# A hybrid decoder layer on one core: RWKV values centred before the recurrence, fewer products in the attention scores, routing done tile by tile, and a new order of the front steps

## The chip, the cores and the metric

One core of one Trainium2 chip runs the whole kernel. The time is device microseconds (us) of one execution, the median of three runs; the profile comes from one further execution. TensorE (PE in the rows) does matrix products and transposes into eight PSUM banks, VectorE (DVE) and ScalarE (ACT) work element by element, GpSimd (POOL) does a few helper steps, and SyncE (SP) issues nearly all DMAs in the order in which they are written.

## The reference, cut to what matters

A layer for 256 tokens of width 1024, all in float32. Two mixers run side by side on one projection of the normed input. The first is a sparse attention (eight heads, three branches of scores: compressed, selected, window). The second is RWKV-7 with eight heads of 64:

```
state = state * w_t + (state @ a_t) b_t^T + v_t k_t^T          # per head, 64 x 64
y_t   = state @ r_t
y     = (y - mean(y)) * rsqrt(var(y) + eps) * ln_w + ln_b       # mean and var over the 64 of a head
y     = y + sum(r * k * r_k) * v                                # the bonus
out   = y * g                                                   # the gate
```

The index of `y` inside a head is the index of `v`, and nothing in the recurrence mixes those indices, so taking the head's mean off `v` before the recurrence takes it off `y` as well. The bonus uses `v` as it is. After the mixers come an output projection with residual, a cross attention over 256 memory tokens, and a mixture of experts: the four best of 32 experts for each token, softmax weights over those four, two matrices per expert with a clamped SwiGLU between them, and the weighted sum added to the residual.

## The kernel before, in words

The tokens are two tiles of 128. The front projects with 256-column weight jobs through three slots, and each load waits until the job three places earlier has been used. RWKV runs in four chunks of 64 tokens: products inside a chunk, the inverse of a triangular matrix in 15 product steps (`inv` 0 to 14), then a short recurrence over the chunks (`chunk`: U from the state, and the state's growth `ds`). Its buffers lie in `ring`, 96 KB per partition, which later receives the expert weights. So the first expert piece is loaded only after `rwkv_out` has come twice, once for each token tile.

The middle of the front is a list of steps, `ORDER`, worked out ahead and written out by hand. Each engine walks the same list and does its own part of each step, in order; semaphores are the only tie between engines. The list interleaves four kinds of work: key and value projections of the cross attention (`xk`, `xv`), the attention units (`score`, `exp`, `coef`, `turnp`, `pv`), the compressed branch (`cmp`...), and RWKV (`tok`, `parts`, `g3`, `inv`, `akv`, `z`, `qt`, `chunk`, `y`, `ymean`, `yvar`). `tile()` hands PSUM banks 0 to 6 out in turn, so a step on PE also waits until the engine that reads the tile seven places earlier has freed its bank. `CROSS` is a second list of that kind for the cross attention.

Steps that the change touches: `tok` 3 transposes the values, and ACT copies them out. `chunk` c computes U and, in the same step, `ds`, whose products of K with V and of B with U alternate per head (L633, L634) behind the wait for U. `ymean` is a product of `y` with a block of 1/64 (L667) and a subtraction on DVE (L1364); then ACT squares, PE averages the squares (L674), ACT takes the inverse root, and DVE finishes in seven operations per tile: a product, four scale-and-shift (L1371), the bonus (L1375), the gate (L1376). `keep_busy` issues products whose result nobody reads (L353). The output projection's first halves (attention rows) need no RWKV, its second halves wait for `rwkv_out`.

After the cross attention, the router's logits are made while the last output projection finishes. `turn_rows` (L914) transposes the residual into token rows `h`. DVE then picks the four best of each token (both tiles together), PE counts places with triangular and full ones (L942 to L947), DVE makes rank and selection (`choose`, L1495), and PE gathers the first pair of experts' tokens (`gather`, L955). DVE scales them (`fill_slots`, L1589) and the expert loop starts (`hidden`, L998; second matrix L1032).

The expert weights stream through `ring` in six pieces of 2 MB per expert, each loaded over the piece of the expert before as soon as PE has used it. The first pieces of six later experts are loaded ahead into buffers of the front.

Of the kernel before, what the change touches and what calls it, by code (L numbers as in the profile page):

```python
# [12 lines left out]
P = 128  # L13
F32 = mybir.dt.float32
I32 = mybir.dt.int32
ALU = mybir.AluOpType
# [4 lines left out]
T = 256  # L21
# [74 lines left out]
def build(nc, a, out):  # L96

    ctx = ExitStack()
    with ctx:
# [75 lines left out]
        YC = [view(ring, 9216 + 512 * tt, 512) for tt in range(TT)]  # L175
        SQ = view(ring, 13312, 512)
# [92 lines left out]
        def matrix(q, tt, p):  # L269
# [4 lines left out]
        ORDER = [('xk', 0), ('cmpin',), ('xk', 1), ('kxn', 0), ('xkn', 0), ('tok', 0), ('parts', 0), ('xkn', 1),  # L274
                 ('kxn', 1), ('xk', 2), ('parts', 1), ('g3',), ('xk', 3), ('xkn', 2), ('inv', 0), ('kxn', 2),
                 ('inv', 1), ('xkn', 3), ('cmp',), ('cmph',), ('xv', 0), ('score', 0), ('score', 1), ('cmpout',),
                 ('kcn',), ('exp', 0), ('exp', 1), ('xv', 1), ('gates',), ('coef', 0), ('cmpsc',), ('xv', 2),
                 ('turnp', 0), ('turnc', 0), ('coef', 1), ('inv', 2), ('tok', 3), ('inv', 3), ('kxn', 3), ('pv', 0),
                 ('turnp', 1), ('turnc', 1), ('inv', 4), ('score', 2), ('inv', 5), ('xv', 3), ('inv', 6), ('exp', 2),
                 ('score', 3), ('inv', 7), ('exp', 3), ('coef', 2), ('pv', 1), ('akv',), ('inv', 8), ('turnp', 2),  # L280
                 ('coef', 3), ('score', 4), ('turnp', 3), ('exp', 4), ('inv', 9), ('exp', 5), ('score', 5), ('pv', 2),
                 ('pv', 3), ('inv', 10), ('coef', 4), ('coef', 5), ('xv', 4), ('inv', 11), ('turnp', 4), ('tok', 1),
                 ('inv', 12), ('inv', 13), ('turnp', 5), ('score', 6), ('exp', 6), ('pv', 4), ('score', 7),
                 ('inv', 14), ('exp', 7), ('xv', 5), ('coef', 6), ('z',), ('coef', 7), ('tok', 2), ('qt',), ('pv', 5),
                 ('chunk', 0), ('xv', 6), ('chunk', 1), ('turnp', 6), ('y', 0), ('pv', 6), ('turnp', 7), ('chunk', 2),
                 ('pv', 7), ('chunk', 3), ('ymean', 0), ('y', 1), ('xv', 7), ('ymean', 1), ('yvar', 0), ('yvar', 1)]

        CROSS = [('project', 0), ('project', 1), ('norm', 0), ('score', 0), ('score', 1), ('prob', 0), ('project', 2),
                 ('prob', 1), ('norm', 1), ('project', 3), ('norm', 2), ('turn', 0), ('turn', 1), ('score', 2),
                 ('score', 3), ('prob', 2), ('score', 4), ('score', 5), ('prob', 3), ('pv', 0), ('prob', 4),  # L290
                 ('norm', 3), ('turn', 2), ('turn', 3), ('turn', 4), ('score', 6), ('prob', 5), ('score', 7),
                 ('pv', 1), ('prob', 6), ('prob', 7), ('turn', 5), ('xo', 0), ('pv', 2), ('turn', 6), ('turn', 7),
# [3 lines left out]
        TOKS = [0, 3, 1, 2]  # L296
# [10 lines left out]
        def _(pe):  # L307
# [198 lines left out]
            def tok_step(kind):  # L506
                pe.wait_ge(sem("rwkv_ready"), 1)
                for tt in range(TT):
                    t = tile("tok", kind, tt, freed=("tok", TOKS.index(kind) * 2 + tt + 1))
# [74 lines left out]
            def akv_step():  # L584
                pe.wait_ge(sem("tok"), 4)
# [25 lines left out]
            def chunk_step(c):  # L611
# [12 lines left out]
                if c < 3:  # L624
                    pe.wait_ge(sem("tok"), 8)
                    t = tile("ds", c, freed=("state", c + 1))
                    for p in range(4):
                        for q in range(2):
                            cols = slice((2 * p + q) * HD, (2 * p + q + 1) * HD)
                            o = t[64 * q:64 * q + 64, p * HD:(p + 1) * HD]  # L630
                            if p == 0:
                                pe.wait_ge(sem("u"), 2 * c + q + 1)
                            pe.matmul(o, tokK[rows, tt, cols], tokV[rows, tt, cols], start=True, stop=False)  # L633
                            mm = pe.matmul(o, tokB[rows, tt, cols], U[rows, matrix(q, tt, p), :],  # L634
                                           start=False, stop=True)
                    mm.then_inc(sem("tile_ready"), 1)
# [27 lines left out]
            def ymean_step(tt):  # L664
                pe.wait_ge(sem("y"), 2 * tt + 2)
                t = tile("ymean", tt, freed=("y_centred", tt + 1))
                pe.matmul(t, blk64[:, :], Y[tt], start=True, stop=True).then_inc(sem("tile_ready"), 1)  # L667

            def yvar_step(tt):
                if tt:  # L670
                    keep_busy(4)
                pe.wait_ge(sem("y_squared"), tt + 1)
                t = tile("yvar", tt, freed=("y_rs", tt + 1))
                pe.matmul(t, blk64[:, :], SQ, start=True, stop=True).then_inc(sem("tile_ready"), 1)  # L674
# [40 lines left out]
            def score_step(u):  # L715
# [7 lines left out]
                for b, keys in enumerate((ksT, kwT)):  # L723
# [1560 lines left out]
```

## Time and profile before

| | us |
|---|---|
| median of three runs (1260.03 to 1260.55) | 1260.43 |
| the profiled execution | 1261.0 |
| its span, first to last instruction | 1259.3 |

| engine | busy us | share of the span |
|---|---|---|
| PE | 1219.6 | 97% |
| PE weight loads | 613.0 | 49% |
| DVE | 362.1 | 29% |
| ACT | 190.3 | 15% |
| POOL | 55.3 | 4% |

Busy shares are averages over stages with different limits, so the stages have to be read one at a time. Times in the views count from the first instruction. In the views a group of instructions of one line is merged to one row with its count; one float32 product is two MATMUL records. "idle before <-releaser" says how long the engine stood still before a row and what ended that. The granted clock is 1.00 for 2.4 GHz.

### The profile page before, as it was taken

What the parts mean: (1) busy time and instruction counts of PE and PEld (TensorE: products, weight loads), DVE (VectorE), ACT (ScalarE), POOL (GpSimd) and SP (SyncE); (2) the same over time, 40 slices, a digit from 0 to 9 for tenths busy, and PEclk for the clock granted to TensorE, in tenths of its full rate; (3) what the DMA queues carried; (4) which work ended last, traced back from release to release, by engine and by line L of the source; (5) the groups of instructions that cost most, each with busy time, mean ns of one, the idle gap of its engine ahead of it and who ended that gap; (6) DMA issues with size and microseconds to landing.
All of it is one profiled execution on the core that took longest, in us unless ns stands there. A gap on an engine that the chain in (4) does not pass through costs nothing.

```text
span 1259.3 us, 19130 instructions
## 1 busy us (share of the span) xinstructions
PE 1219.6 (97%) x7754; PEld 613.0 (49%) x7754; DVE 362.1 (29%) x853; ACT 190.3 (15%) x433; POOL 55.3 (4%) x107
## 2 busy tenths in 40 slices
PE   9999999999999999989899999999999898989898
PEld 8888888788844343323333343343433232333332
DVE  4457784414063121212112121221212121212111
ACT  2342356214110000000000001000000000000001
POOL 6210012010100000000000000000000000000000
PEclk9999999999999999999999999999999999999999
DMA  7333211395789999999999999999999999999997
GB/s 261 137 138 128 103 69 36 119 416 201 303 317 424 428 428 428 430 427 429 428 428 427 416 399 428 428 427 427 429 428 430 426 431 426 431 426 430 428 428 316
DMA packets 36343, 442.61 MB, mean 351 GB/s; under 512 B 4032, under 2 KB 4160, under 8 KB 6592
## 3 DMA queue, kind: packets, MB, share of 16 engines
q1 hardware_dynamic: 35424, 440.24, 83.7%
q10 hardware_dynamic: 864, 1.57, 0.4%
q8 instruction: 43, 0.70, 0.2%
q14 instruction: 12, 0.10, 0.0%
HBM read 440.75 MB, written 1.05 MB: 351 GB/s over the span
## 4 chain that ended last, share of the span: by engine, by line
PE 67%; DMA 30%; DVE 1%; ACT 1%; issue 0%; SPq 0%; ACTq 0%; DVEq 0%
DMA sb_ring<-in_mlp_w 30%; PE ps L998 23%; PE ps L1032 9%; PE ps L329 8%; PE ps L955 3%; PE ps L965 2%; PE ps L693 2%; PE ps L836 2%; PE ps L787 2%; PE ps L977 1%; PE ps L563 1%; PE ps L1018 1%; PE ps L342 1%; PE ps L430 1%; PE ps L413 1%; PE ps L888 1%
## 5 line engine op out<-in xcount | busy, mean ns | idle before, releaser
L998 PE MATMUL ps<-sb_ring,sb_xv 128*64 128x512 f32 x1960 | 439.7, 597 | 28.4 <-DMA sb_ring<-in_mlp_w 27.5
L998 PEld LDWEIGHTS ps<-sb_ring,sb_xv 128*64 128x64 f32 x1960 | 133.6, 137 | 309.0 <-issue 252.2
L1032 PE MATMUL ps<-sb_ring,sb_xv 128*64 128x512 f32 x1024 | 228.4, 596 | 0.0
L1614 DVE TENSOR_SCALAR sb_early<-ps 128x256 f32<-128x256 f32 x64 | 27.2, 425 | 645.3 <-PE ps L998 639.7
L1032 PEld LDWEIGHTS ps<-sb_ring,sb_xv 128*64 128x64 f32 x1024 | 71.7, 137 | 133.0 <-issue 130.8
L1654 ACT ACTIVATE sb_early<-sb_early 128x256 f32<-128x256 f32 (+2 forms) x69 | 28.2, 408 | 509.0 <-DVE sb_early L1614 506.2
L1654 ACT ACTIVATE sb_early<-ps 128x512 f32<-128x512 f32 (+2 forms) x39 | 21.1, 543 | 279.7 <-PE ps L1032 265.8
L965 PE MATMUL ps<-sb_early 64*128 64x512 f32 x248 | 61.6, 615 | 0.0
L955 PE MATMUL ps<-sb_early,sb_hnT 128*128 128x128 f32 x512 | 59.9, 275 | 0.0
L955 PEld LDWEIGHTS ps<-sb_early,sb_hnT 128*128 128x128 f32 x512 | 58.4, 192 | 0.2 <-DVE sb_early L1495 0.2
L329 PE MATMUL ps<-sb_hnT,sb_wsl 128*128 128x256 f32 x256 | 56.1, 379 | 0.0
L329 PEld LDWEIGHTS ps<-sb_hnT,sb_wsl 128*128 128x128 f32 x256 | 48.7, 190 | 7.1 <-issue 0.5
L1589 DVE TENSOR_TENSOR sb_xv<-ps,sb_xv 128x512 f32<-128x512 f32 x32 | 22.1, 691 | 54.9 <-PE ps L955 54.9
L1018 PEld LDWEIGHTS ps<-sb_ident,sb_xv 128*128 128x128 f32 x128 | 12.9, 141 | 50.9 <-issue 26.0
L977 PE MATMUL ps<-sb_early,sb_hot 32*64 32x512 f32 x256 | 35.9, 613 | 0.0
L693 PE MATMUL ps<-sb_wsl,sb_ox 128*128 128x256 f32 x128 | 31.6, 391 | 0.0
L1654 ACT ACTIVATE sb_xv<-ps 128x256 f32<-128x256 f32 x64 | 24.0, 375 | 50.0 <-PE ps L1018 50.0
L965 PEld LDWEIGHTS ps<-sb_early 64*128 64x128 f32 x248 | 21.3, 186 | 19.8 <-issue 19.8
L787 PE MATMUL ps<-sb_mixT,sb_wsl 128*128 128x256 f32 x128 | 28.1, 380 | 0.8 <-DVE sb_mixT L1376 0.8
L1018 PE MATMUL ps<-sb_ident,sb_xv 128*128 128x128 f32 x128 | 28.1, 301 | 0.5 <-DVE sb_xv L1621 0.5
L836 PE MATMUL ps<-sb_hnT,sb_wsl 128*128 128x256 f32 x128 | 28.4, 380 | 0.0
L329 PE MATMUL ps<-sb_ox,sb_wsl 128*128 128x256 f32 x128 | 28.2, 380 | 0.0
(376 smaller groups left out, 1021.7 us busy)
## 6 DMA issues: line engine op xcount, KB each, us to landing
sb_ring<-in_mlp_w SPq DMA_DIRECT2D x183, 2048.0 KB, 20.6
sb_wsl<-in_w_front SPq DMA_DIRECT2D x31, 1024.0 KB, 4.9
sb_ring<-in_mlp_w SPq DMA_DIRECT2D x5, 1024.0 KB, 21.7
sb_wsl<-in_mlp_w SPq DMA_DIRECT2D x3, 1024.0 KB, 8.9
sb_spare<-in_mlp_w SPq DMA_DIRECT2D x2, 1024.0 KB, 8.8
sb_ring<-in_mlp_w SPq DMA_DIRECT2D x4, 512.0 KB, 13.8
sb_wsl<-in_w_values SPq DMA_DIRECT2D x1, 1120.0 KB, 5.0
sb_wsl<-in_w_front ACTq DMA_DIRECT2D x4, 256.0 KB, 7.2
```

Of the source, the lines that this page charges most:

```text
L329: mm = pe.matmul(t[:, g * T:(g + 1) * T], w[:, k, g * P:(g + 1) * P], act[:, k, :], start=k == 0, stop=k == KD - 1)
L693: return pe.matmul(t[:, 0:T], memT[:, k, tt * P:(tt + 1) * P], wjob(J_XV[j])[:, k, :], start=k == 0, stop=k == KD - 1)
L787: mm = pe.matmul(t[:, g * T:(g + 1) * T], w[:, k, g * P:(g + 1) * P], mixT[:, k, :], start=k == 0 and g == 0, stop=k == KD - 1, skip_group ...
L836: mm = pe.matmul(t[:, g * T:(g + 1) * T], w[:, k, g * P:(g + 1) * P], hnT[:, k, :], start=k == 0, stop=k == KD - 1)
L955: mm = pe.matmul(psum[:, 4 + k // 4, k % 4 * PAIR:(k % 4 + 1) * PAIR], h[:, tt, k * P:(k + 1) * P], sel[:, tt, :], start=tt == 0, stop=tt ...
L965: mm = pe.matmul(psum[:, 2 * tt + o2, :], selgT[par][r, tt, :], yb[r, :], start=False, stop=False, skip_group_check=True)
L977: return pe.matmul(psum[64 * half:64 * half + 64, 4 + n, :], hot[r, :], bias1[r, :], start=not last, stop=last)
L998: mm = pe.matmul(psum[64 * half:64 * half + 64, 4 + n, :], xgT[:, k, SLOTS * par:SLOTS * par + SLOTS], w[:, at + 512 * half:at + 512 * hal ...
L1018: mm = pe.transpose(psum[:, 6, m * P:(m + 1) * P], actv[:, m * P:(m + 1) * P], ident[:, :])
L1032: mm = pe.matmul(psum[64 * o2:64 * o2 + 64, 7, :], actT[:, 2 * n + m, 64 * q:64 * q + 64], ring[:, at + 512 * o2:at + 512 * o2 + 512], sta ...
L1614: dve.tensor_scalar(gl, psum[:, 4 + n, 0:256], 7.0, None, ALU.min).then_inc(sem("glu"), 1)
L1654: return act.activation(o, x, func, **kw)
```

## The change

The values are turned by PE as before, but DVE takes them out and subtracts the head's mean (`v_centred`); `ymean` is gone. Once the attention gates are done, DVE forms `(bonus + ln_b) * g` and ACT `g * ln_w` (`gated`), so that the end of RWKV is three DVE operations per tile, one of them ahead of the inverse root. The two score products of a head group (selected and window keys) become one of twice the columns. `ds` is a step of its own; all products of K with V come before the wait for U. `ORDER` and `CROSS` are written anew. The routing handles one token tile after the other, the turned rows are made per token tile behind the logits, the first gather is split by token tile, and ten of fourteen `keep_busy` products after the cross list and before `yvar` 1 are gone. `choose(1)` and the softmax weights come later on DVE.

```diff
-        TOKS = [0, 3, 1, 2]
+        TOKS = [0, 1, 2]
...
     # PE
             def akv_step():
-                pe.wait_ge(sem("tok"), 4)
+                pe.wait_ge(sem("v_centred"), 2)
...
+            def ds_step(c):
+                tt, rows = c // 2, slice(64 * (c % 2), 64 * (c % 2) + 64)
+                pe.wait_ge(sem("tok"), 6)
+                t = tile("ds", c, freed=("state", c + 1))
...
+                for q, p, cols, o in grown:
+                    pe.matmul(o, tokK[rows, tt, cols], tokV[rows, tt, cols], start=p == 0, stop=False,
+                              skip_group_check=True)
+                pe.wait_ge(sem("u"), 2 * c + 2)
+                for q, p, cols, o in grown:
+                    mm = pe.matmul(o, tokB[rows, tt, cols], U[rows, matrix(q, tt, p), :], start=False, stop=p == 3,
+                                   skip_group_check=True)
+                mm.then_inc(sem("tile_ready"), 1)
...
-            def ymean_step(tt):
-                pe.wait_ge(sem("y"), 2 * tt + 2)
-                t = tile("ymean", tt, freed=("y_centred", tt + 1))
-                pe.matmul(t, blk64[:, :], Y[tt], start=True, stop=True).then_inc(sem("tile_ready"), 1)
-
             def yvar_step(tt):
-                if tt:
-                    keep_busy(4)
                 pe.wait_ge(sem("y_squared"), tt + 1)
...
-                for b, keys in enumerate((ksT, kwT)):
-                    for g in range(NSA_G):
-                        r = slice(64 * g, 64 * g + 64)
-                        mm = pe.matmul(both[g][:, b * T:b * T + nk], qT[r, j, tt * P:(tt + 1) * P],
-                                       keys[r, 0:nk], start=True, stop=True)
-                        if b == 1:
-                            mm.then_inc(sem("tile_ready"), 1)
+                for g in range(NSA_G):
+                    r = slice(64 * g, 64 * g + 64)
+                    pe.matmul(view(both[g], 0, 2, T)[:, :, 0:nk], qT[r, j, tt * P:(tt + 1) * P], kswT[r, :, 0:nk],
+                              start=True, stop=True).then_inc(sem("tile_ready"), 1)
...
-            turn_rows(0)
             crossed_sum(False)
             router_step(3)
             crossed_sum(True)
             pe.wait_ge(sem("logits_T"), 1)
...
+            turn_rows(0)
+            keep_busy(2)
+            places_step(0)
             turn_rows(1)
-
-            keep_busy(6)
...
+            keep_busy(2)
+            pe.wait_ge(sem("selected"), 1)
+            pe.wait_ge(sem("h_rows"), 2)
...
+            first_gather(0, range(4))
+            places_step(1)
+            first_gather(0, range(4, KD))
...
+            pe.wait_ge(sem("selected"), 2)
+            pe.wait_ge(sem("h_rows"), 4)
+            first_gather(1, range(4))
+            first_gather(1, range(4, KD))
...
-            keep_busy(4)
-            pe.wait_ge(sem("selected"), 1)
-            pe.wait_ge(sem("h_rows"), 4)
-            gather()
     # DVE
+            def tok_step(kind):
+                if kind != 3:
+                    return
+                heads = slice(88, 96)
+                for tt in range(TT):
+                    b = ready(dve, "tok", 3, tt)
+                    values = view(psum[:, b, :], 0, 8, HD)
+                    link(dve.reduce_sum(st[:, heads], values, AX))
+                    link(stt(view(tokV[:, tt, :], 0, 8, HD), bcast(st[:, heads].unsqueeze(2), P, 8, HD), -1.0 / HD,
+                             values, ALU.mult, ALU.add), "v_centred")
+            def gated_step():
+                dve.wait_ge(sem("gg"), 2)
+                for p in range(4):
+                    link(stt(bonus[:, p, :], bonus[:, p, :], vec("rwkv_ln_b", p), gT[:, p, :], ALU.add, ALU.mult),
+                         "bonus_gated" if p == 3 else "vector_step")
+            def yout_step(tt):
...
+                link(dve.tensor_tensor(y, y, gT[:, :, now], ALU.mult))
+                dve.wait_ge(sem("y_rs"), tt + 1)
+                link(dve.tensor_tensor(Y[tt], Y[tt], SQ[tt], ALU.mult))
+                link(dve.tensor_tensor(orT[:, :, now], y, bonus[:, :, now], ALU.add), "rwkv_out")
...
+                link(dve.max(best[:, tt, :], lw[:, tt, :]))
+                link(dve.memset(best[:, tt, TOPK:8], LEAST))
+                if tt == 0:
+                    ranked(0)
+            numbered(0)
+            ranked(1)
+            numbered(1)
...
+            fill_slots(0, (0,))
+            gates_made()
+            fill_slots(0, (1,))
     # ACT
+            def gated_step():
+                act.wait_ge(sem("bonus_gated"), 1)
+                for p in range(4):
+                    ins = f(gT[:, p, :], gT[:, p, :], ACT.Copy, scale=vec("rwkv_ln_w", p))
+                    link(ins, "gg" if p == 3 else "scalar_step")
```

In the new `ORDER` the part behind `xv` 2 begins `exp` 1, `inv` 2, `coef` 1, `inv` 3, `gated`, `tok` 3, `inv` 4, `kxn` 3, `xv` 3, and its end is `ds` 0, `turnp` 6, `coef` 7, `chunk` 1, `xv` 6, `ds` 1, `y` 0, `turnp` 7, `chunk` 2, `pv` 6, `ds` 2, `ysq` 0, `pv` 7, `chunk` 3, `yvar` 0, `y` 1, `ysq` 1, `yout` 0, `xv` 7, `yvar` 1, `yout` 1. In the new `CROSS`, `project` 2 stands ahead of the first norm.

## Rows read from the trace of the kernel before

**Rows 1.** The page's chain of work that ended last, shares by engine.

```profile
PE 67%; DMA 30%; DVE 1%; ACT 1%; issue 0%; SPq 0%; ACTq 0%; DVEq 0%
```

**Rows 2.** Busy time by stretch: PE, PEld, DVE, ACT, POOL, clock, DMA share, GB/s.

```profile
350.00:356.00 6.00, 6.00 (x49) 5.27 (x50) 4.53 (x19) 1.33 (x2) 0.00 (x0) 1.00 0.39 162
400.00:479.00 79.00, 79.00 (x401) 29.64 (x400) 15.53 (x43) 5.18 (x12) 0.00 (x0) 1.00 1.01 427
...
479.00:622.00 143.00, 134.48 (x656) 47.45 (x654) 25.65 (x72) 10.43 (x25) 0.00 (x0) 1.00 1.01 429
```

**Rows 3.** Timeline of SyncE's DMA queue, first expert pieces issued by the loop.

```profile
356.36 123.17 SPq L2135 DMA_DIRECT2D sb_ring<-in_mlp_w  x30
```

**Rows 4.** Timeline of PE, 210 to 219 us: `ds` 0, `xv` 6, `chunk` 1, `turnp` 6.

```profile
210.76 0.34 PE L633 MATMUL ps<-sb_ring 64*64 64x64 f32 x4
...
211.89 3.72 PE L693 MATMUL ps<-sb_wsl,sb_ox 128*128 128x256 f32 x16
...
215.54 0.68 PE L620 MATMUL ps<-sb_ring 64*64 64x64 f32 x16
...
218.37 1.09 PE L747 MATMUL ps<-sb_ident,sb_qx 128*128 128x128 f32 x8
```

**Rows 5.** Groups by line, 104 to 247 us: the product for the mean.

```profile
L667 PE MATMUL ps<-sb_ring,sb_early 128*128 128x512 f32 x4 | 2.1, 618 | 0.0
```

**Rows 6.** Timeline, 236 to 247 us: the end of RWKV.

```profile
236.88 1.05 PE L353 MATMUL ps<-sb_ones 128*128 128x128 f32 x8
...
237.85 1.13 PE L674 MATMUL ps<-sb_ring,sb_early 128*128 128x512 f32 x2
...
246.72 3.50 PE L787 MATMUL ps<-sb_mixT,sb_wsl 128*128 128x256 f32 x15 [0.84 <-DVE sb_mixT L1376]
```

**Rows 7.** Groups by line, 104 to 247 us: DVE operations like the added ones.

```profile
L1148 DVE SCALAR_TENSOR_TENSOR sb_qx<-sb_early,ps 128x512 f32<-128x512 f32 x8 | 5.5, 686 | 3.2 <-PE ps L726 3.0
...
L1148 DVE SCALAR_TENSOR_TENSOR sb_kxT<-sb_kxT,sb_xv,sb_early 128x256 f32<-128x256 f32 x8 | 3.9, 485 | 0.3
...
L1430 DVE TENSOR_REDUCE sb_st<-sb_qx 128x4 f32<-128x512 f32 x4 | 2.7, 686 | 0.1
```

**Rows 8.** Timeline of DVE, 163 to 188 us: its two long waits.

```profile
174.58 1.42 DVE L1325 TENSOR_TENSOR sb_ring<-ps,sb_early 128x512 f32<-128x512 f32 x2 [0.74 <-PE ps L563]
...
182.50 1.41 DVE L1148 SCALAR_TENSOR_TENSOR sb_qx<-sb_early,ps 128x512 f32<-128x512 f32 x2 [2.25 <-PE ps L726]
```

**Rows 9.** Timeline of PE around one `score` step of the second token tile.

```profile
197.28 1.14 PE L726 MATMUL ps<-sb_hn 64*128 64x256 f32 x8
...
198.34 0.33 PE L762 MATMUL ps<-sb_early,sb_spare 128*64 128x128 f32 x2
```

**Rows 10.** Timeline of PE in the cross attention: three transposes, then scores.

```profile
305.06 1.38 PE L865 MATMUL ps<-sb_ident,sb_hn 128*128 128x128 f32 x6
...
306.27 1.89 PE L857 MATMUL ps<-sb_kxT,sb_qx 128*128 128x256 f32 x8
```

**Rows 11.** Timeline of the routing, 343 to 356 us.

```profile
343.63 1.09 PE L914 MATMUL ps<-sb_ident,sb_xv 128*128 128x128 f32 x8
...
344.56 0.53 PE L810 MATMUL ps<-sb_ones,sb_early 128*128 128x32 f32 x4
...
346.49 0.61 PE L934 MATMUL ps<-sb_ident,sb_early 128*128 128x32 f32 x4
...
347.39 0.54 DVE L1148 SCALAR_TENSOR_TENSOR sb_early<-ps,sb_st,sb_smalls 128x32 f32<-128x32 f32 x2 [3.45 <-ACT sb_st L1654]
...
347.84 1.50 PE L353 MATMUL ps<-sb_ones 128*128 128x128 f32 x12
...
351.47 3.84 PE L955 MATMUL ps<-sb_early,sb_hnT 128*128 128x128 f32 x32
...
355.24 7.09 PE L998 MATMUL ps<-sb_ring,sb_xv 128*64 128x512 f32 x32
```

**Rows 12.** Busy time by stretch, the last 5 us; columns as in rows 2.

```profile
1254.00:1259.00 5.00, 1.05 (x10) 0.58 (x7) 1.38 (x2) 1.19 (x2) 0.00 (x0) 0.83 0.54 210
```

More of the change, by code:

```diff
@@ L174, in build @@
         Y = [view(ring, 8192 + 512 * tt, 512) for tt in range(TT)]
-        YC = [view(ring, 9216 + 512 * tt, 512) for tt in range(TT)]
-        SQ = view(ring, 13312, 512)
+        SQ = [view(ring, 9216 + 512 * tt, 512) for tt in range(TT)]
         mfull = view(ring, 14336, 7, P)
@@ L273, in build @@
         units = [(tt, j) for tt in range(TT) for j in range(4)]
[L274 to L286, printed above, removed]
@@ L508, in tok_step @@
                 for tt in range(TT):
-                    t = tile("tok", kind, tt, freed=("tok", TOKS.index(kind) * 2 + tt + 1))
+                    t = tile("tok", kind, tt, freed=("v_centred", tt + 1) if kind == 3 else
+                             ("tok", TOKS.index(kind) * 2 + tt + 1))
                     for p in range(4):
@@ L623, in chunk_step @@
                                 mm.then_inc(sem("tile_ready"), 1)
[L624 to L635, printed above, removed]
-                    mm.then_inc(sem("tile_ready"), 1)
+            def ds_step(c):
+                tt, rows = c // 2, slice(64 * (c % 2), 64 * (c % 2) + 64)
+                pe.wait_ge(sem("tok"), 6)
+                t = tile("ds", c, freed=("state", c + 1))
+                grown = [(q, p, slice((2 * p + q) * HD, (2 * p + q + 1) * HD),
+                          t[64 * q:64 * q + 64, p * HD:(p + 1) * HD]) for p in range(4) for q in range(2)]
+                for q, p, cols, o in grown:
[6 more added lines that the diff above has]
+                mm.then_inc(sem("tile_ready"), 1)
             def y_step(tt):
@@ L906, in router_step, with turn_rows @@
                     mm.then_inc(sem("logits_made"), 1)
-            def turn_rows(half):
-                pe.wait_ge(sem("h_added"), 2 * half + 6)
-                for tt in range(TT):
-                    t = tile("rows", tt, half, freed=("h_rows", 2 * half + tt + 1))
+            def turn_rows(tt):
+                for half in range(2):
+                    t = tile("rows", tt, half, freed=("h_rows", 2 * tt + half + 1), bank=(0, 1, 3, 0)[2 * tt + half])
                     for k in range(4):
@@ L931, in _ @@
             pe.wait_ge(sem("logits_T"), 1)
-            t = tile("logits", freed=("chosen", 1))
+            t = tile("logits", freed=("chosen", 2))
             for tt in range(TT):
@@ L1443, in _ @@
             steps = {"cmpin": cmpin_step, "cmph": cmph_step, "gates": gates_step, "kcn": kcn_step, "y": y_step,
-                     "parts": parts_step, "g3": g3_step, "inv": inv_step, "akv": akv_step, "chunk": chunk_step,
-                     "ymean": ymean_step, "yvar": yvar_step, "xk": xk_step, "kxn": kxn_step, "cmpsc": cmpsc_step,
+                     "parts": parts_step, "g3": g3_step, "inv": inv_step, "akv": akv_step, "chunk": chunk_step, "ds": ds_step,
+                     "tok": tok_step, "gated": gated_step, "yout": yout_step, "xk": xk_step, "kxn": kxn_step, "cmpsc": cmpsc_step,
                      "score": score_step, "coef": coef_step}
@@ L1489, in _, with choose @@
                 residual("xout", j)
-            def choose(j):
-                for tt in range(TT):
+            def choose(j, tiles_of=range(TT)):
+                for tt in tiles_of:
                     for par in range(2):
@@ L1583, in light, with fill_slots @@
                    .then_inc(sem("hot"), 1)
[L1585 to L1586 removed]
+            def fill_slots(j, halves_of=range(2)):
+                for n in halves_of:
                     dve.wait_ge(sem("gathered"), j * 2 + 1 + n)
@@ L1606, in item @@
                 ins.then_inc(sem("gated"), 1)
-                if not par and not last:
-                    choose(j + 1)
                 if first:
                     first_tables()
+                elif not par and not last:
+                    choose(j + 1)
                 for n in range(2):
@@ L1933, in _ @@
             token_rs("crossed")
-            for half in range(2):
-                for tt in range(TT):
+            for tt in range(TT):
+                for half in range(2):
                     b = ready(act, "rows", tt, half)
```

138 lines of the change are left out of this document (76 added, 62 removed).

## The prediction

> **What bounds the kernel now.** I read the chain of waits first. It is TensorE for two thirds and DMA for most of the rest [rows 1], so busy shares of the other engines (VectorE 29%) say nothing yet; the question is where the two take turns. The table of stretches answers it [rows 2]. From 350 to 356 us the DMA engines are 0.39 busy: the ring and the buffers ahead are full, and nothing may be loaded until the expert loop uses a piece. The queue's own timeline shows the first piece of the loop issued at 356.36 [rows 3], 1.1 us after the first product of the first expert at 355.24 [rows 11]. From 400 us on the DMA share is 1.01 at 427 GB/s, and between 479 and 622 us TensorE works 134.48 of 143 us, that is, it waits for weights [rows 2]. So the stream of weights, once started, runs as fast as it can, and it starts with the first expert's first product. What the front saves before 355.24 comes off the end one to one; what it saves on an engine that TensorE doesn't wait for comes to nothing. The front is TensorE's: there the reader looks for products that go and for the short waits of TensorE, and then for VectorE's queue, which feeds it.
>
> **The recurrence (`ds`).** Before, `ds` 0 without a wait takes 211.89 - 210.76 = 1.13 us, and U of chunk 1 takes 0.68. Together that is 1.81, but from the start of U to the step behind `ds` 1 the trace has 218.37 - 215.54 = 2.83 [rows 4]. The 1.02 between is the wait for VectorE's U and products that trickle out behind it. In the new list `xv` 6 (3.65 us, 215.54 - 211.89) stands between U and `ds` 1, and `pv` 6 between U and `ds` 2, so U is there in time. Chunk 2 has the same pattern. Gain 2 x 1.0 = 2.0 us. If that cover failed, the K products ahead of the wait would still hide about half; the bounds are 1.0 and 2.0.
>
> **The mean and the end.** The two `ymean` products go: 2.1 us busy in four records [rows 5], on TensorE's path, as nothing else could run. Ahead of the last `yvar` TensorE ran filler from 236.88 to 237.85 while it waited for ACT: 0.97 us [rows 6]. In the new list the last square is made beside `xv` 7 (some 3.7 us), so neither filler nor wait is needed. At the end TensorE waits 0.84 us for the last gate on VectorE [rows 6], because two tiles of seven operations run one after the other. Three operations per tile are left, one of them ahead of the root; two of 0.69 each lie behind the first halves of the output projection (some 7 us). That wait goes, and next in line are the second halves themselves, which TensorE can start at once. Together 2.1 + 0.97 + 0.84 = 3.9 us. Bounds: 3.1, if VectorE's last steps are still late by as much, and 3.9.
>
> **What it costs in the middle.** The taking out of the values moves from ACT to VectorE: per tile a sum over the heads and a fused subtraction from PSUM. The nearest rows are 0.686 for a reduction over 512 elements (from SBUF) and 0.686 for a fused operation from PSUM [rows 7]; with 0.03 between operations, four cost 2.9 us. `gated` adds four fused operations of 256 elements at 0.485 [rows 7], 2.1 us, and four scaled copies on ACT, which has room there because TensorE's turns come later. So VectorE gets 5.0 us more between 163 and 188 us. In that stretch it waited for TensorE twice, 0.74 and 2.25 us [rows 8], together 3.0; the rest of it is full. The 3.0 hide as much of the new work, and 2.0 us are left over. VectorE is then late with `score` 4 and 5 and with `inv` 10, whose result `inv` 11 needs, and this in turn is on the way to `z` and the chunks. What is queued behind `gated` and `tok` 3 on VectorE is `inv` 4 and `kxn` 3; for `inv` 4 TensorE waits only at `inv` 6, for `kxn` 3 not at all in this stage. PSUM banks come back later too: `tok` 3's now wait for VectorE instead of ACT. I take a loss of 2.0 us, with 0 (the list has enough other TensorE work) and 5.0 (none of it hides) as ends.
>
> **The scores.** One step of the second tile is 8 records of 256 columns and lasts 198.34 - 197.28 = 1.06 us [rows 9]. The first expert shows 32 records of 512 columns in 7.09 us, two at a time, so 0.44 for a pair [rows 11]; two pairs are 0.88, plus the same start of some 0.2: 1.08. No gain. Bounds: if the two head groups no longer overlapped, four records in a row would be 1.76, that is 0.7 us more in each of four steps and half that in the four of the first tile, 4.2 in all; if the step ran without its gaps, it would be 0.88, a gain of 0.2 and 0.1, in all 1.2. I take 0: the groups stay on different rows of the array, as before.
>
> **The cross attention.** The one visible loss is at three transposes, six records, that take 306.27 - 305.06 = 1.21 us [rows 10], where eight take 0.93 [rows 11]: about 0.5 us of waiting for probabilities. In the new list the same three stand in a row behind `norm` 3. I take 0, with 0 and 0.5 as ends. `project` 2 moves ahead of a norm; the order of SyncE's loads is the same, each still behind the use of its slot.
>
> **The routing.** Today eight transposes run ahead of the last sums for the logits, 344.56 - 343.63 = 0.93 us [rows 11]; in the change they come after, so the logits are 0.9 us earlier. From the logits' product to the first expert it is 355.24 - 346.49 = 8.75 us, with VectorE as the limit up to the gather. In the change TensorE is the limit: logits 0.6, sixteen transposes (records; 0.93 for eight) 1.9, four fillers (12 records for six lasted 1.50) 1.0, places and counts some 1.1 in three parts, gather 3.84 [rows 11]: 8.4. VectorE's chain for one tile is about half of today's, and it needs to be ahead only at the first half of the gather. Gain 0.9 + 0.3 = 1.2 us. Ends: 0.5, if the second half's places come late, and 2.0, if a part of the filler lies in waits. The scaling of the second half of the slots now comes behind the softmax weights; it is needed only at the fifth of eight weight rows of the first expert.
>
> **The sum.** 2.0 + 3.9 - 2.0 + 1.2 = 5.1 us. The profiled execution, 1261.0, would be 1255.9. It lies 0.6 above the median of the runs shown, 1260.43; against that the forecast is **1255.3**.
>
> **One thing that speaks against it.** Four of fourteen filler products are left. The granted clock is 1.00 in the routing today, 350 to 356 us [rows 2], behind filler and full products; it falls to 0.83 over the last 5 us, where TensorE works only 1.05 of 5.0 [rows 12]. So it can fall when TensorE rests. The Trainium skill, page "TensorE: Matmul & The Clock Gate", section "Part 4: PE-mode transpose", adds that a transpose does not count as work for the clock in the way a product does; if so, the new routing, with sixteen of its records in two blocks between short products, is where it would fall. No run here shows that yet; today's routing, which has such a block on either side of the logits, shows no fall.
>
> **Rivals.** *VectorE has cover*: the middle costs nothing, since the new list places `xv` 3, the turns and two `pv` there. For it: TensorE has 3.7 us of projection per `xv` to place freely. Against: VectorE is full around it. 1255.3 - 2.0 = 1253.3. *VectorE has none*: all 5.0 us reach TensorE, because `inv` 11 hangs on VectorE's queue. For it: the inverse is one chain. Against: the two waits in rows 8. 1255.3 + 3.0 = 1258.3. *The clock falls in the routing* (slower than before): from the transposes to the first expert TensorE would run at 1.2 GHz instead of 2.4. Gather 3.84, transposes 1.9 and the first 7.09 us of the expert would double: 12.8 us more, 1268; it is slower than before from 5.1 us of work at half clock on. Against: the waits of TensorE get shorter. *The gain doesn't arrive*: if the loads ahead were still running when the expert loop starts, an earlier start would only wait for them. They leave 61% of 350 to 356 us free [rows 2], 3.7 us, and move with the front; the routing needs 1.2 of it. Time 1260.4.
>
> **Chances.** Forecast, 1254.3 to 1257.3, 0.48; VectorE has cover 0.18; has none 0.22; the clock 0.08; gain doesn't arrive 0.04. The range reaches from the first rival with a gain of about 1 us in scores, cross and routing, 1252.2, to the second with 1.2 us of lost terms, 1259.5. About 0.2% (2.5 us) is what a measurement of this kernel can tell from no change; faster by more ends at 1257.9. Faster: 0.48 + 0.18 + a fifth of 0.22 = 0.70. Within: the rest of 0.22 and 0.04, less 0.02 for sums of bad ends = 0.20. Slower: 0.08 + 0.02 = 0.10.
>
> **What would show it.** Right, if the first expert's first product stands near 350 us, the wait of TensorE ahead of the output projection's second halves is gone, U to the step behind shows no wait, `inv` 11 stands some 2 us later than before, and the first gather begins before both tiles are chosen. Wrong in the middle, if `inv` 11 is at its old place or over 4 us later; wrong in the scores, if a step lasts 1.3 us or more; wrong in the routing, if TensorE waits for VectorE between the two halves of the gather, or if the clock there reads under 1.00; wrong altogether, if the first expert starts earlier and the end doesn't.

## The result and the profile after

The new kernel takes 1258.38 us (median of 14 runs, 1255.55 to 1260.56), the kernel before 1260.99 beside it (14 runs). The ratio is 0.998, with a 95% interval of 0.9973 to 0.9986: 2.6 us gained, between 1.8 and 3.4, where 5.1 had been forecast. The span of the profiled execution is 1255.7 us.

The stream of weights behaves as read in [rows 2, 3]. It starts with the first expert and is then the bound. First its queue, then busy time by stretch (columns as in rows 2; the third stretch is the routing):

```profile
353.90 2.90 SPq L2180 DMA_DIRECT2D sb_ring<-in_mlp_w  x3
```

```profile
350.00:356.00 6.00, 5.82 (x40) 3.85 (x40) 5.04 (x20) 1.54 (x2) 0.00 (x0) 1.00 0.34 108
479.00:622.00 143.00, 135.55 (x666) 48.69 (x665) 25.20 (x71) 10.82 (x26) 0.00 (x0) 1.00 1.01 429
342.00:356.00 14.00, 13.38 (x102) 10.65 (x103) 8.11 (x37) 5.41 (x10) 0.00 (x0) 1.00 0.69 244
```

The queue's first piece goes out at 353.90 instead of 356.36, 2.46 earlier. So the gain is made in the front, and the question is where the other 2.6 us of it went. TensorE's timeline answers it; first the middle:

```profile
165.93 0.46 PE L565 MATMUL ps<-sb_ring 64*64 64x64 f32 x15 [0.52 <-issue]
166.32 3.72 PE L690 MATMUL ps<-sb_wsl,sb_ox 128*128 128x256 f32 x16
...
174.03 0.45 PE L565 MATMUL ps<-sb_spare 64*64 64x64 f32 x12
176.66 1.03 PE L565 MATMUL ps<-sb_spare 64*64 64x64 f32 x52 [2.18 <-issue]
...
180.05 0.33 PE L565 MATMUL ps<-sb_ring 64*64 64x64 f32 x2 [0.47 <-issue]
...
191.75 3.72 PE L690 MATMUL ps<-sb_wsl,sb_ox 128*128 128x256 f32 x16
195.40 1.16 PE L565 MATMUL ps<-sb_spare 64*64 64x64 f32 x64
...
204.07 1.16 PE L565 MATMUL ps<-sb_ring 64*64 64x64 f32 x64 [0.45 <-DVE sb_ring L1340]
```

`inv` 6 does 12 of its 64 records, and then TensorE stands still for 2.18 us with nothing that released it ("issue"); inside `inv` 4 and `inv` 7 it does so for 0.52 and 0.47. Together 3.17 us, against 0.42 in the same stretch of the kernel before, whose rows are:

```profile
179.91 0.80 PE L563 MATMUL ps<-sb_ring 64*64 64x64 f32 x37 [0.42 <-issue]
...
187.59 3.72 PE L693 MATMUL ps<-sb_wsl,sb_ox 128*128 128x256 f32 x16
191.24 1.16 PE L563 MATMUL ps<-sb_spare 64*64 64x64 f32 x64
```

`xv` 4 starts at 191.75 instead of 187.59 and `inv` 11 at 195.40 instead of 191.24: 4.16 late. A stop costs more than its idle time: from its start to the next step `inv` 6 takes 3.59 us and `inv` 4 and 7 take 1.87 each, where an unbroken step takes 1.09, so the three cost 4.06; the one stop before cost about 0.75. Most of the rest stands at `turnp` 1, where TensorE waits twice for VectorE, 0.55 together. At `inv` 14 TensorE waits 0.45 for VectorE, and `ds` 0 is 4.56 late (215.32; [rows 4] have it at 210.76). Then the tail, and behind it the first row of the output projection in the kernel before:

```profile
215.32 0.64 PE L634 MATMUL ps<-sb_ring 64*64 64x64 f32 x16
...
217.38 0.68 PE L622 MATMUL ps<-sb_ring 64*64 64x64 f32 x16
217.99 3.72 PE L690 MATMUL ps<-sb_wsl,sb_ox 128*128 128x256 f32 x16
221.64 0.68 PE L634 MATMUL ps<-sb_ring 64*64 64x64 f32 x16
...
238.08 27.79 PE L781 MATMUL ps<-sb_mixT,sb_wsl 128*128 128x256 f32 x128
```

```profile
238.81 7.07 PE L787 MATMUL ps<-sb_mixT,sb_wsl 128*128 128x256 f32 x32
```

No wait between U (217.38) and the step behind `ds` 1, no filler, and all 128 records of the output projection in one row: its second halves wait for nothing, where [rows 6] show 0.84. The projection starts at 238.08, before at 238.81: `ds` 0 was 4.56 late, so the tail won 5.29, and 0.84 more at the second halves, in all 6.1.

### The profile page after: what moved, and what is told of

The parts are those of the page before. It is cut to its first block, busy times and chain, and to the rows that moved or that the text cites. A ratio compares the mean times of both kernels' runs of the same rounds, so it can differ in the third digit from the quotient of the medians.

```text
span 1255.7 us, 19028 instructions
## 1 busy us (share of the span) xinstructions
PE 1214.6 (97%) x7700; PEld 607.5 (48%) x7700; DVE 362.7 (29%) x854; ACT 191.3 (15%) x435; POOL 55.6 (4%) x107
## 4 chain that ended last, share of the span: by engine, by line
PE 71%; DMA 27%; DVE 1%; issue 1%; ACT 0%; ACTq 0%; SPq 0%; DVEq 0%
DMA sb_ring<-in_mlp_w 26%; PE ps L1017 25%; PE ps L1051 10%; PE ps L330 8%; PE ps L974 3%; PE ps L984 3%; PE ps L690 2%; PE ps L830 2%; PE ps L781 2%; PE ps L996 2%; PE ps L565 1%; PE ps L1037 1%; PE ps L343 1%; PE ps L431 1%; PE ps L414 1%
## 5 line engine op out<-in xcount | busy, mean ns | idle before, releaser
L974 PE MATMUL ps<-sb_early,sb_hnT 128*128 128x128 f32 x480 | 56.0, 275 | 0.0
L974 PEld LDWEIGHTS ps<-sb_early,sb_hnT 128*128 128x128 f32 x480 | 54.8, 192 | 0.0
L1659 DVE TENSOR_TENSOR sb_xv<-sb_early 128x256 f32<-128x256 f32 x64 | 27.2, 425 | 2.2
```

The source lines that it names most:

```text
L974: mm = pe.matmul(psum[:, 4 + k // 4, k % 4 * PAIR:(k % 4 + 1) * PAIR], h[:, tt, k * P:(k + 1) * P], sel[:, tt, :], start=tt == 0, stop=tt ...
L1659: dve.tensor_tensor(actv[:, n * 256:(n + 1) * 256], ll, sg, ALU.mult) \
```

## The experiments

Two views of the new kernel frame them. The first is VectorE's timeline, and GpSimd's beside it, where `gated` and `tok` 3 stand:

```profile
164.62 1.36 DVE L1163 SCALAR_TENSOR_TENSOR sb_ring<-sb_ring,sb_xv 128x256 f32<-128x256 f32 x1
166.02 1.53 DVE L1163 SCALAR_TENSOR_TENSOR sb_ring<-sb_ring,sb_xv 128x256 f32<-128x256 f32 x3
167.58 0.69 DVE L1385 TENSOR_REDUCE sb_st<-ps 128x8 f32<-128x512 f32 x1
168.31 0.69 DVE L1163 SCALAR_TENSOR_TENSOR sb_ring<-sb_st,ps 128x512 f32<-128x512 f32 x1
```

```profile
164.66 1.04 POOL L2114 TENSOR_TENSOR sb_qx<-sb_qx,sb_st 128x512 f32<-128x512 f32 x1 [7.18 <-DVE sb_st L1468]
```

The first operation of `gated` takes 1.36 us, the other three 1.53 together, so `gated` lasts from 164.62 to 167.55, 2.93 us; the four operations of `tok` 3 take 2.9 more (to 170.44, two of them shown). VectorE got 5.8 us more, not 5.0. The second view is the DMA engines from 171 to 174 us and from 174 to 175 us (queue, packets, MB, share of 16 engines):

```profile
q1 hardware_dynamic: 122, 1.00, 97.0%
```

```profile
q1 hardware_dynamic: 22, 0.05, 12.5%
q8 instruction: 1, 0.02, 5.9%
```

The profile's page counts 42 packets of the kind "instruction" with 0.69 MB in the whole run, 16.4 KB each. From the first standstill to the second TensorE does 15 + 16 + 12 + 64 + 4 + 12 = 123 records (`inv` 4, `xv` 3, the turns, `inv` 5, `score` 2, `inv` 6), each with a weight load, and 10 wait instructions (two of the kernel's waits in each): 256 instructions. From the second to the third it is 52 + 4 + 8 + 62 = 126 records and 4 waits: 256 again. The packets fit the standstills in time as well: in the new kernel three of them end at 164.50, 175.27 and 178.71, and TensorE goes on at 165.93, 176.66 and 180.05. In all profiles of this case there are 22 standstills between 155 and 215 us, and each ends 1.2 to 1.6 us after the end of such a packet. So TensorE's own program comes in blocks of 256 instructions over the DMA engines, and at 174 us a block's packet comes only when a 1 MB weight load has passed. The Trainium skill, page "Advanced Engine Details and Errata", section "ISA Cache", has the same size for a line of that cache, 16 KB or 256 instructions; the trace agrees.

That gave two theories for the middle, P (the program comes late) and V (VectorE's queue got too long). In the table below, "first expert" is the start of its first product in the profile, and the median is set against that of the kernel before beside it.

| run | first expert, against 355.24 | median, against before | ratio, 95% |
|---|---|---|---|
| new kernel | -2.45 | -2.6 | 0.9973 to 0.9986 |
| a_load_late | -2.72 | -2.6 | 0.9971 to 0.9989 |
| b_gated_late | -5.36 | -4.4 | 0.9954 to 0.9978 |
| c_both | -5.54 | -6.0 | 0.9940 to 0.9967 |
| d_no_centring | -5.77 | -6.0 | 0.9934 to 0.9964 |
| f_kxn_late | -5.80 | -5.6 | 0.9939 to 0.9966 |
| g_best | -6.68 | -5.9 | 0.9935 to 0.9963 |
| s_swap | -4.57 | -5.1 | 0.9947 to 0.9974 |
| r_old_routing | -0.98 | -1.6 | 0.9975 to 0.9993 |
| x_before_plus | +1.83 | +1.2 | 0.9999 to 1.0018 |

In every row the two columns agree within 1 us: what the front gains arrives at the end.

**The load moved away.** In SyncE's queue:

```diff
+                if j == J_OUT[0]:
+                    sp.wait_ge(sem("tile_ready"), tiles["inv", 10, 1][1] + 1)
```

> Only change against the new kernel: the load of the first output-projection weights (1 MB, issued when xv 3 is done, on the DMA engines from 171.03 to 174.58 us) waits for inv 10 as well; no instruction of TensorE, VectorE or ScalarE changes. Theory P (TensorE's own program comes in 16 KB packets on the same DMA engines, one per 256 instructions, and the packet at 174.32 us was queued behind this load): the 2.18 us in which TensorE waits for nothing inside inv 6 shrinks to 0.5 us or less, inv 11 moves from 195.40 to about 193.5, the first expert from 352.79 to about 351, time 1.5 to 2 us less than the new kernel. Theory V (the middle is late only because VectorE's queue got 5.0 us longer): nothing moves, the 2.18 us stay, inv 11 at 195.4, time the same as the new kernel.

TensorE's timeline of this run:

```profile
177.63 0.33 PE L565 MATMUL ps<-sb_ring 64*64 64x64 f32 x2 [0.74 <-issue]
...
182.48 0.57 PE L565 MATMUL ps<-sb_ring 64*64 64x64 f32 x21 [0.38 <-issue]
...
190.40 1.16 PE L565 MATMUL ps<-sb_ring 64*64 64x64 f32 x64 [0.98 <-issue]
```

The 2.18 us are gone, and nothing is won: with the 0.50 in `inv` 4 the standstills still sum to 2.60, at later blocks, and `inv` 11 stands at 195.14. From 161 to 192 us no weights move in this run, so the load was not what made the blocks late in general. P as stated falls, since it made the load the reason why a packet is late; V had the time right, but not the shift of the standstills.

**VectorE relieved, in three ways.** First `gated` moved behind `inv` 11 (ScalarE's part behind `ds` 0), then the centring left out, then `gated` and `tok` 3 only swapped:

```diff
-                 ('inv', 2), ('coef', 1), ('inv', 3), ('gated',), ('tok', 3), ('inv', 4), ('kxn', 3), ('xv', 3),
+                 ('inv', 2), ('coef', 1), ('inv', 3), ('tok', 3), ('gated',), ('inv', 4), ('kxn', 3), ('xv', 3),
```

> Only change against the new kernel: the four fused operations of gated (2.93 us on VectorE from 164.62) run ahead of score 6, where VectorE waits 3.54 us, and ScalarE's four scaled copies after ds 0. Theory V: VectorE is 2.9 us less behind in 165 to 185 us, inv 10 and 11 come about 2 us earlier (inv 11 near 193.4), time 1.5 to 2 us less. Theory P: the standstill of about 2 us in inv 6 stays, as the load and the program's blocks stand where they were; only the short waits for VectorE (0.32 and 0.23 at turnp 1) go, inv 11 at 194.8 or later, time 0 to 0.6 us less.

> The new kernel with the values taken out of PSUM by ScalarE again, and not centred (the mean over each head is left out, so this part of the computation is missing); VectorE has 2.9 us less between 167.6 and 170.5, gated stays. If every us on VectorE there reaches TensorE: inv 11 about 2.9 us earlier, near 192.5, and the standstill in inv 6 shrinks under 1 us, as with gated late; time about 2.5 to 3 us less than the new kernel. If gated alone was one too many and the centring would fit: inv 11 at 194.5 or later, time under 1 us less.

> The new kernel with tok 3 ahead of gated in the list; VectorE then takes the values out of PSUM while GpSimd does its 1.04 us operation at 164.66, and gated's first operation comes after it. In the new kernel that operation took 1.36 us instead of the 0.485 of its three sisters, and GpSimd's ran beside it. If GpSimd holds up a VectorE operation that has all its operands in SBUF, and not one that reads PSUM: the four of gated take 2.06 us instead of 2.93, the values as long as before, and inv 11 and the first expert come 0.9 us earlier (about 194.5 and 351.9), time 0.9 us less than the new kernel. If the 1.36 us has another cause (the first operation of its kind, the order): 2.9 us again, nothing moves.

Moving `gated` brings the first expert to 349.88, 2.9 us earlier (1.8 by the medians), and the standstills shrink from 3.17 to 1.2. TensorE's waits from 160 to 206 us in that run (line, releaser: us in total, times, longest):

```profile
PE ps L565 <- issue: 1.2, 2, 1.0
PE ps L565 <- DVE sb_ring L1340: 0.8, 1, 0.8
```

Leaving out the centring instead brings 3.3 (3.4 by the medians), with `gated` as long as before, 2.92. Each is 2.9 us of VectorE, and either one gives nearly all there is: with the other half still in place, `inv` 11 is only 0.95 and 0.84 late. The excess over what fits is one of them, not both. The swapped run, VectorE and GpSimd:

```profile
164.48 0.69 DVE L1385 TENSOR_REDUCE sb_st<-ps 128x8 f32<-128x512 f32 x1
...
167.37 2.05 DVE L1163 SCALAR_TENSOR_TENSOR sb_ring<-sb_ring,sb_xv 128x256 f32<-128x256 f32 x4
```

```profile
164.53 1.04 POOL L2114 TENSOR_TENSOR sb_qx<-sb_qx,sb_st 128x512 f32<-128x512 f32 x1 [7.17 <-DVE sb_st L1468]
```

The four take 2.05 instead of 2.93, 0.51 each with the gap, and the operations that read PSUM last 0.69 beside GpSimd as always. So GpSimd held up the first of `gated`. The Trainium skill, page "SBUF — State Buffer", section "SBUF: two separate sides", says that an operation of VectorE with two SBUF inputs and one of GpSimd that reads SBUF exclude each other; the trace agrees. The run with `gated` late shows it once more: one of the four lasts 2.22 there, beside two operations of GpSimd that take 3.88. The first expert came 2.1 us earlier, not 0.9. The other 1.2 go with the standstill of `inv` 6, which is gone too: only 0.22 is left in `inv` 4. In its place TensorE waits for ScalarE ahead of `inv` 5:

```profile
172.63 1.16 PE L565 MATMUL ps<-sb_spare,sb_ring 64*64 64x64 f32 x64 [1.26 <-ACT sb_early L1693]
```

Set against the two shifted runs below, which keep GpSimd's operation beside `gated` and have next to no standstills, `xv` 4 is 1.0 earlier here (189.64 instead of 190.64), near the 0.9.

**The blocks shifted.** 64 instructions more ahead of the middle, once as filler at the start (16 products more), once as waits for a semaphore long reached (128 of them, two to an instruction):

```diff
-            keep_busy(11)
+            keep_busy(27, 48)
```

```diff
+            for _ in range(128):
+                pe.wait_ge(sem("eps_set"), 1)
```

> Only change against the new kernel: the 11 filler products of 128 columns at the very start become 27 of 48 columns, so 64 instructions more stand ahead of everything on TensorE and its work there lasts as long. Theory P: the standstills with no releaser move 64 instructions (32 records) to the front: inv 4 would stand still after 17 records instead of 49, inv 5 after 49 of its 64 instead of inv 6 after 12, inv 7 after 30 instead of 62; the longest need not be 2.18 us, as the packet's place against the load moves. Any theory in which a semaphore or a PSUM bank is behind them: they stay at the same records (49, 12, 62).

> The new kernel with 64 instructions that only wait for a semaphore long reached, on TensorE between the queries' products, where its queue is far ahead of the array; they cost no time there. The program's blocks of 256 then end 64 instructions earlier, as in the run with the shift at the start, whose profile has no standstill left and, the later start taken off, a first expert 1.1 us earlier than the new kernel. Expected if the standstills are the program's blocks: no standstill without a releaser over 0.3 us between 160 and 205, first expert at 351.7, time 1 to 2.5 us less than the new kernel (more than 1.1 if the standstill also lets the clock fall in some executions, as the profile of the run with the old routing shows at 178.02 for 3.41 us), and a smaller spread of the runs than the 5 us of the new kernel. If the delay is VectorE's alone: first expert at 352.8, time the same.

Both edits cost time of their own where they stand (the step of `kcmp`, at 151.46 in the new kernel, starts at 160.03 and 156.50), so their medians, 1265.53 and 1262.94, say nothing; the waits, expected to be free, took 5.04. In the second the clock also fell for a while near 97 us, and its runs spread over 5.0 us in 11, where a smaller spread than the new kernel's was expected. Taken off, the two agree: `xv` 4 at 199.21 - 8.57 = 190.64 and 195.68 - 5.04 = 190.64, the first expert at 351.67 and 351.68, 1.1 us earlier than in the new kernel. The standstill in `inv` 6 is gone in both. In the second one of 0.16 is left, and it stands where the shift puts the end of a block, after 17 records of `inv` 4:

```profile
169.48 0.50 PE L567 MATMUL ps<-sb_ring 64*64 64x64 f32 x17
170.14 0.92 PE L567 MATMUL ps<-sb_ring 64*64 64x64 f32 x47 [0.16 <-issue]
```

TensorE's longest waits in the middle of the first run:

```profile
PE ps L741 <- POOL sb_qx L2114: 0.9, 1, 0.9
PE ps L729 <- DVE sb_ring L1163: 0.7, 1, 0.7
PE ps L741 <- DVE sb_spare L1338: 0.5, 2, 0.3
PE ps L722 <- DVE sb_qx L1163: 0.4, 1, 0.4
PE ps L565 <- DVE sb_ring L1340: 0.4, 1, 0.4
```

No "issue" is among them; the waits for VectorE show instead, the longest by way of GpSimd, whose operation itself waits for VectorE's `sb_st`. So the standstills are worth 1.1 us, and without them `xv` 4 is still 190.64 - 187.59 = 3.05 late. They had stood where VectorE's waits would have been, which is why taking the load away freed nothing. Of the shifted places that I had named, only the one in `inv` 4 shows a rest of a standstill; the others vanished.

**The extra work alone, in the kernel before.** Four fused operations with no effect on the values, where `gated` stands:

```diff
+            def extra_step():
+                for p in range(4):
+                    link(stt(bonus[:, p, :], bonus[:, p, :], 0.0, bonus[:, p, :], ALU.mult, ALU.add))
```

> The kernel before, with four fused operations of 256 columns more on VectorE (bonus times 0 plus bonus, so no value changes) between inv 3 and kxn 3, where gated's stand in the new kernel; some 2.9 us. Nothing else of the change is in it. Cover as in the forecast (VectorE's waits of 0.74 and 2.25 us swallow up to 3.0 us of new work): inv 11 at 191.2 to 191.6, first expert 355.2 to 355.6, time the same as before. No usable cover (those waits are for TensorE steps which themselves wait for VectorE's earlier results, so nothing is swallowed): inv 11 at 193 to 194.2, first expert about 357 to 358, time 2 to 3 us more than before.

They took 1.80 us rather than 2.9, and `inv` 11 starts at 191.21, as before (191.24): covered, as the forecast had it, though only 1.80 of its 3.0 are tried. The profiled execution is slower for another reason, 27 us later (the medians do not tell this kernel from the one before; busy time by stretch, columns as in rows 2):

```profile
218.00:220.00 2.00, 2.00 (x29) 1.88 (x26) 0.85 (x2) 0.02 (x1) 0.00 (x0) 0.64 0.00 0
220.00:222.00 2.00, 2.00 (x54) 1.67 (x56) 0.00 (x0) 1.17 (x2) 0.00 (x0) 0.51 0.00 0
```

The granted clock went to the lower of its levels behind the wait for U, 1.06 us in this run. From `chunk` 1 to the output projection it is 25.15 us instead of 23.27; 0.36 is the longer wait, 1.5 the clock.

**The new kernel once more.**

> The new kernel unchanged, one more profile. If the standstill in inv 6 comes from where the program's blocks end, it stands at the same record (after 12 of 64) again, its length within 1 us of 2.18; the clock may or may not fall behind it.

There is one run of it, 1258.61. The timeline, then busy time by stretch:

```profile
176.36 1.76 PE L565 MATMUL ps<-sb_spare 64*64 64x64 f32 x52 [1.90 <-issue]
```

```profile
174.00:176.00 2.00, 0.46 (x14) 0.31 (x12) 1.93 (x3) 0.73 (x2) 0.00 (x0) 1.00 0.01 4
176.00:178.00 2.00, 1.64 (x52) 1.57 (x52) 1.89 (x4) 0.00 (x0) 0.00 (x0) 0.59 0.03 8
178.00:180.00 2.00, 2.00 (x40) 1.62 (x40) 1.86 (x5) 0.00 (x0) 0.00 (x0) 0.56 0.00 0
```

The standstill is at the same record again, and this time the clock falls behind it. From its end to `xv` 4 it is 15.69 us instead of 15.09: 0.6 us. It falls likewise in the run with the old routing, whose front is the same, and not in the first profile of the new kernel. It may add to the spread of the new kernel's runs (5.0 us in 14 runs; the kernel before beside it has 3.5 in 14, c_both, which has no long standstill, 1.8 in 5), but that is not shown: how often the clock falls is not known from three profiles.

**The old routing in the new kernel.** All routing parts of the change were taken back.

> The new kernel with the routing of the kernel before (both tiles chosen together, eight transposes ahead of the last sums, six filler products, then the whole gather, slots filled after the weights). The forecast priced the new routing at 1.2 us: first expert at 354.0, time 1.2 us more than the new kernel. The traces of before and after, read against the last projection's end, give 0.6 us (logits 0.9 earlier, the chain behind them 0.3 longer): first expert at 353.4.

From the last projection's products (335.00) to the first expert (354.26) it is 19.26 us, in the kernel before 355.24 - 335.97 = 19.27, in the new one 352.79 - 334.08 = 18.71. The new routing is worth 0.56. Where the rest of the forecast's 1.2 stays, the new kernel's timeline shows:

```profile
343.77 0.61 PE L926 MATMUL ps<-sb_ident,sb_early 128*128 128x32 f32 x4
...
345.95 0.38 PE L936 MATMUL ps<-sb_early,sb_before 128*128 128x32 f32 x2 [0.21 <-DVE sb_early L1536]
...
347.91 1.13 PE L948 MATMUL ps<-sb_early,sb_hnT 128*128 128x128 f32 x8 [0.22 <-DVE sb_early L1536]
...
352.79 0.65 PE L1017 MATMUL ps<-sb_ring,sb_xv 128*64 128x512 f32 x2 [0.18 <-issue]
```

The logits are 2.72 us earlier than in [rows 11], and the first expert 2.45: the chain between lasts 9.02 instead of the 8.4 that I summed. The difference is the 0.21, 0.22 and 0.18 of the rows.

**A version that beats both.** The load late and `gated` late together, then `kxn` 3 moved behind `chunk` 1 as well, then without that but `gated` behind `chunk` 0:

> Both edits at once. If the two causes add up (each stands for a part of the 4.2 us by which inv 11 is late): inv 11 between 191.5 and 192.5, first expert near 350, time 2.5 to 4 us less than the new kernel, that is about 5 to 6.5 less than the kernel before. Theory V alone: as the run with gated late. Theory P alone: as the run with the load late.

> The run with both edits (gated late, load late), and besides kxn 3 (4.3 us on VectorE from 170.32 in that run) moved behind the second chunk of the recurrence, beside xv 6. If VectorE's queue still sets the middle, inv 11 comes another 1 to 2 us earlier than that run's 191.99 and the first expert at 348 to 349. If TensorE itself is the bound there by now (9.2 to 10.0 of each 10 us from 160 to 200), nothing is won, and what the late kxn 3 holds up of the recurrence may cost up to 1 us.

> As the run with both edits (gated late, load late), but gated runs after chunk 0 instead of ahead of score 6, so that it no longer holds up the evacuation of inv 13, for which inv 14 waits 0.77 us there. Expected: that wait at 0.3 us or less, first expert near 349.2, time 0.3 to 0.7 us less than that run. If gated now delays the state of ds 0 (VectorE has about 4 us there): a wait of TensorE for VectorE at chunk 1, and no gain.

With both edits the kernel takes 1254.35 us (ratio 0.9953), 6.0 less than the kernel before beside it, where the new one gained 2.6. Its first expert is only 0.18 earlier than with `gated` late alone, so by the profiles the load adds next to nothing; the medians of these two are 1.6 apart, with runs that overlap. `kxn` 3 brings the first expert only 0.3 us further, and the median not at all: from 160 to 205 us TensorE's waits sum to 1.4 us in that run, so little is left to win there. With `gated` behind `chunk` 0 the wait at `inv` 14 is still 0.44, and the first expert, at 348.56, is 1.1 us earlier than in c_both; the medians of the two, 1254.83 and 1254.35, each against its own kernel before, do not tell them apart.

## Why the prediction was right or wrong

The direction, the place of the gain and how it reaches the end held: the stream of weights is the bound, and it starts as much earlier as the front is shorter. Two terms of the sum were mis-sized.

| term | forecast | measured |
|---|---|---|
| recurrence, mean, end | +5.9 | +6.1 |
| middle | -2.0 | -4.6 |
| scores | 0 | 0 |
| cross attention and what lies between | 0 | +0.3 |
| routing | +1.2 | +0.6 |
| first expert | 5.1 earlier | 2.45 earlier |

*The middle* is the step that failed. Its own test was "over 4 us later" for `inv` 11; it is 4.16. The 4.6 come apart into five parts, 2.0 + 0.9 + 0.2 + 1.1 + 0.4:
- The 2.0 of the forecast. That VectorE's two waits [rows 8] swallow some 3 us held: the extra work was 5.8, and without the standstills `xv` 4 was 3.05 late, so 2.8 were covered. The operations from PSUM had the price of [rows 7], 0.69, and three of `gated`'s four theirs, 0.51 each with the gap.
- 0.9: the first took 1.36, as GpSimd's operation ran beside it. [Rows 7] show only means of operations that had been spared that; I read no row of GpSimd in the stretch where I put the new work.
- 0.2: the cover was 2.8, not 3.0.
- 1.1: the standstills. Before, the one such wait was 0.42; the view of waits showed it as "issue", and I passed over it.
- 0.4: the wait of `inv` 14 for VectorE, which the forecast did not look for behind `inv` 11.

The path was another one too. The forecast had the delay arrive through `score` 4 and 5 and `inv` 10; in the shifted run, where no standstill hides them, the waits stand at `turnp` 1, `score` 3, `akv`, `turnp` 2 and `score` 5, and none at `inv` 10 or 11. And the five parts are a sum over different runs: the 0.9 and the 1.1 come from an experiment each, the 0.2 is what is left.

So the rival "VectorE has none" had the time, 1258.3, and the wrong reason: cover there was. The run with 1.80 us of extra work in the kernel before, and the two runs in which one half of the new work was taken away and the other cost less than 1 us, are against it.

*The routing*: from the last projection's products to the logits it is 0.8 less, near the 0.9 forecast. But "TensorE is the limit" was wrong up to the first gather, where it waits for VectorE twice in spite of two fillers ahead of each. Between the two halves of the gather it does not wait, and the clock stays at 1.00 through the routing, so the rival of a clock that falls there did not come. The rule of the Trainium skill, page "TensorE: Matmul & The Clock Gate", section "Part 4: PE-mode transpose", that I set against the change shows no effect here: two blocks of eight transposes, clock 1.00. The clock did fall in this kernel, but behind a standstill in the middle, where I had not looked for it.

*Tail, scores, cross*: close to what was worked out. `ds` lasts 1.03 instead of 1.13 and waits for nothing; a score step of the second tile lasts 1.06, as in [rows 9].

What stays open: why a block's packet comes late. In the run with the load moved, packets come late with no weights moving. A wait for another engine ahead of it is not needed: in the run with `gated` late TensorE waits for none between 160 us and its standstill of 0.97, which ends at 176.84. Nor is it known why the wait for U was longer in the run with the extra work.

## What to carry to other kernels

Cover for new work is a sum over waits less everything else that lands in them: price an added operation together with what the neighbouring engine does at that moment, and expect an excess to cost more than itself: here some 3 us of it came out as 4.2, with standstills of the program among them, and in some executions the clock fell as well. Before a list is rewritten, look for "issue" waits inside a row of equal products, and count the instructions between two of them. Where two causes stand in one another's shadow, taking one away may show nothing; take each away alone, and then both.

## What the runs showed of the hardware

- TensorE's program arrives in blocks of 256 instructions, as 16.4 KB packets over the DMA engines that carry the weights. In stretches of 64x64 products, where 256 instructions last some 3.4 us (176.66 to 180.05), the next block can come late; TensorE then stands still, mostly in mid-step, 0.2 to 2.2 us in these runs, and goes on 1.2 to 1.6 us after the end of the packet.
- An operation of VectorE with all operands in SBUF lasted 1.36 us instead of 0.49 beside a GpSimd operation of 1.04; one of 0.69 that reads PSUM was not touched.
- The granted clock fell to the lower level behind a standstill of 1.9 and 2.2 us and behind a wait of 1.06, but not in every profile with such a wait; it cost 0.6 us where other waits followed and 1.5 in the recurrence.
